# Two fronts of a transformer kernel: keys and values unflipped, mean from a running sum, probabilities scaled on ScalarE

### Which function is being tuned?

```python
u = _rmsnorm(h, norm_g[i]) @ w_in[i]
a_val, a_glu, a_z, q, k, v, b_z = jnp.split(u, offs, axis=-1)
# convolution: 31 taps, then LayerNorm over channels, swish, gate
a = a_val * sigmoid(a_glu)
y = depthwise_conv(a, conv_w) + conv_b
mu = jnp.mean(y, axis=-1, keepdims=True)
xc = y - mu
y = xc * rsqrt(jnp.mean(xc * xc, axis=-1, keepdims=True) + EPS) * cln_g + cln_b
ya = silu(y) * silu(a_z)
# attention: relative bias inside a band of 128, a sink logit per head
s = q @ k.T * 64 ** -0.5 + bias_band
m = jnp.maximum(jnp.max(s, axis=-1), sink)
e = jnp.exp(s - m)
pr = e / (jnp.sum(e, axis=-1) + jnp.exp(sink - m))
yb = (pr @ v) * silu(b_z)
h = h + jnp.concatenate([ya, yb], axis=-1) @ w_out[i]
```

### What was edited?

In the front, the transposed keys and values are no longer multiplied by a reversed identity: keys are copied from their SBUF tile by ScalarE, values are transposed once, and the bias is read with falling addresses. The sum over the eight channel blocks of the convolution is kept by VectorE in PSUM, block by block, and TensorE sums it over the partitions with one matmul where it had eight. The probabilities are multiplied by the reciprocal of their sum in four ScalarE activations, where VectorE had one instruction; VectorE keeps the reciprocal. In the second block, eight matmuls whose result isn't used read their moving operand with other steps.

```diff
@@ phase_front, scalar
+                def normed(h):
+                    s = st[:, h % 3, :]
+                    act.wait_ge(*fr["over"](h + 1))
+                    for x in range(4):
+                        ins = act.activation(sm[:, x, 0:T], sm[:, x, 0:T], ACT.Copy, scale=s[:, 24 + x:25 + x])
+                    ins.then_inc(fr["normed"].sem, 1)
...
                     if m == 7:
+                        act.wait_ge(ev_done.sem, u0 + SLOTS.index(("k", 1)) + 3)
+                        for x in range(2):
+                            for e in range(2):
+                                ins = act.activation(keysT[DH * e:DH * e + DH, x:x + 3:2, :], k_s[DH * x:DH * x + DH, :, :], ACT.Copy)
+                        ins.then_inc(fr["k_read"].sem, 1)
+                    if m == 8:
                         act.wait_ge(*fr["tok"](1))
-                        act.activation(tok_s[:, :, :, :], ps[:, 2:4, :], ACT.Copy).then_inc(fr["tok_read"].sem, 1)
-                        act.wait_ge(*fr["tok_read"](1))
-                    if m == 8:
-                        act.wait_ge(*fr["turned"](1))
-                        act.activation(v_tok[:, :, :], ps[:, 4, :], ACT.Copy).then_inc(fr["v_read"].sem, 1)
-                        act.activation(keysT[:, :, :], ps[:, 2:4, :], ACT.Copy).then_inc(fr["k_read"].sem, 1)
+                        act.activation(v_tok[:, :, :], ps[:, 2, :], ACT.Copy).then_inc(fr["v_read"].sem, 1)
                         put_sink(0)
+                        act.wait_ge(*fr["y_first"](1))
+                        act.activation(ps[:, 7, T:2 * T], y_ln[:, 0, :], ACT.Copy).then_inc(fr["sum_first"].sem, 1)
                     h, x = (m - 9) // 4, (m - 9) % 4
                     if x == 2 and 0 <= h < PAIRS:
                         exps(h)
+                    if x == 3 and 0 <= h < PAIRS:
+                        normed(h)
@@ phase_front, vector
                             ins = v.scalar_tensor_tensor(y_ln[:, cc, :], taps, w, y, ALU.mult, ALU.add)
-                            if cc == CB - 1:
-                                ins.then_inc(fr["conv"].sem, 1)
-                                v.wait_ge(*fr["conv"](1))
+                            if cc == 0:
+                                ins.then_inc(fr["y_first"].sem, 1)
+                                v.wait_ge(*fr["y_first"](1))
+                                continue
+                            link(ins)
+                            if cc == 1:
+                                v.wait_ge(*fr["sum_first"](1))
                             else:
-                                link(ins)
+                                v.wait_ge(*fr["hi"](cc - 1))
+                            if cc < CB - 1:
+                                link(v.tensor_tensor(ps[:, 7, T:2 * T], ps[:, 7, T:2 * T], y_ln[:, cc, :], ALU.add))
+                            else:
+                                v.tensor_tensor(y_sum[:, :], ps[:, 7, T:2 * T], y_ln[:, cc, :], ALU.add).then_inc(fr["y_sum"].sem, 1)
...
-                        both = bass.AP(tensor=rows.tensor, offset=rows.offset, ap=[dims[0], [P, 2], [1, T]])
+                        both = bass.AP(tensor=rows.tensor, offset=rows.offset + T - 1, ap=[dims[0], [P, 2], [-1, T]])
...
-                def normed(h):
+                def over(h):
                     s = st[:, h % 3, :]
                     v.wait_ge(*fr["exps"](h + 1))
-                    link(v.reciprocal(s[:, 24:28], s[:, 12:16]))
-                    v.tensor_tensor(sm[:, :, 0:T], sm[:, :, 0:T], spread(s[:, 24:28], T, 2), ALU.mult).then_inc(fr["normed"].sem, 1)
+                    v.reciprocal(s[:, 24:28], s[:, 12:16]).then_inc(fr["over"].sem, 1)
...
                     if x == 1 and 0 <= h < PAIRS:
-                        normed(h)
+                        over(h)
@@ phase_front, tensor
                 def mean():
-                    pe.wait_ge(*fr["conv"](1))
-                    for c in range(CB):
-                        mm = pe.matmul(ps[:, 5, 0:T], ones[:, :], y_ln[:, c, :], start=c == 0, stop=c == CB - 1)
-                    mm.then_inc(fr["mean"].sem, 1)
+                    pe.wait_ge(*fr["y_sum"](1))
+                    pe.matmul(ps[:, 5, 0:T], ones[:, :], y_sum[:, :], start=True, stop=True).then_inc(fr["mean"].sem, 1)
...
                     if m == 6:
-                        pe.wait_ge(ev_done.sem, u0 + 5 + 3)
-                        for x, src in enumerate((v_s, k_s)):
-                            for c in range(2):
-                                for t in range(2):
-                                    mm = pe.transpose(ps[:, 2 + x, t * T + c * P:t * T + c * P + P], src[:, c, t * P:t * P + P], ident[:, :])
+                        pe.wait_ge(ev_done.sem, u0 + SLOTS.index(("v", 1)) + 3)
+                        for c in range(2):
+                            for t in range(2):
+                                mm = pe.transpose(ps[:, 2, t * T + c * P:t * T + c * P + P], v_s[:, c, t * P:t * P + P], ident[:, :])
                         mm.then_inc(fr["tok"].sem, 1)
-                    if m == 7:
-                        pe.wait_ge(*fr["tok_read"](1))
-                        pe.wait_ge(*fr["flip_in"](16))
-                        for t in range(2):
-                            pe.matmul(ps[:, 4, t * T:t * T + T], flip_eye[:, :], tok_s[:, 0, 1 - t, :], start=True, stop=True)
-                        for j in range(KV_HEADS):
-                            for t in range(2):
-                                keys = tok_s[:, 1, 1 - t, DH * j:DH * j + DH]
-                                for e in range(2):
-                                    dst = ps[DH * e:DH * e + DH, 2 + j // 2, (j % 2) * T + t * P:(j % 2) * T + t * P + P]
-                                    mm = pe.matmul(dst, keys, flip_eye[:, :], start=True, stop=True)
-                        mm.then_inc(fr["turned"].sem, 1)
@@ phase_within, tensor
-                keep_running(pe, u_next, 8, 2)
+                row = whi[:, u_next % RING, 0:2 * 512]
+                for step in (1, 1, 2, 2, 0, 0, -1, -1):
+                    moving = bass.AP(tensor=row.tensor, offset=row.offset + (511 if step < 0 else 0), ap=[list(row.ap[0]), [step, 512]])
+                    pe.matmul(ps[:, 2, :], whi[:, u_next % RING, 0:P], moving, start=True, stop=True)
```

More of the change, by code:

```diff
@@ L467, in program @@
         v_s = place("v_s", [P, 2, T], at=arena + 1600)
-        tok_s = place("tok_s", [P, 2, 2, T], at=arena + 1088)
         y_sq = place("y_sq", [P, 4, T], at=arena + 1088)
+        y_sum = place("y_sum", [P, T], at=arena + 11528)
         bias_t = place("bias_t", [P, 2, 2, BAND], at=arena + 2112)
-        flip_eye = place("flip_eye", [P, P], at=arena + 3648)
         y_ln = place("y_ln", [P, CB, T], at=arena + 4096)
@@ L480, in program @@
         att_keysT = [place(f"keysT{x}", [P, KV_HEADS, T], at=area + x * KB * 2 * T + 8 * P) for x in range(2)]
-        fr_counts = {"flip_in": 16, "p_in": 16, "p_hi": 1, "p_lo": 1, "gate": 24, "gated": 24, "conv": 1,
-                     "tok": 1, "tok_read": 1, "turned": 1, "v_read": 1, "k_read": 1,
+        fr_counts = {"p_in": 16, "p_hi": 1, "p_lo": 1, "gate": 24, "gated": 24, "y_first": 1, "sum_first": 1, "y_sum": 1,
+                     "tok": 1, "v_read": 1, "k_read": 1,
                      "sink": 8, "scores": 8, "biased": 8, "top": 8, "neg": 8, "exps": 8, "probsT": 8, "probsT_read": 8,
-                     "out": 8, "normed": 8, "mixed": 8, "hi": 8, "lo": 8,
+                     "out": 8, "over": 8, "normed": 8, "mixed": 8, "hi": 8, "lo": 8,
                      "mean": 1, "centred": 1, "y_sq": 2, "var_mm": 2, "var": 1, "dev": 1, "inv": 1, "scaled": 1,
@@ L541, in _ @@
                     if m == 2:
-                        sp.dma_start(flip_eye[:, :], consts[3, :, :]).then_inc(fr["flip_in"].sem, 16)
                         if l == 0:
@@ L854, in scores @@
                         pe.wait_ge(*fr["k_read"](1))
+                        pe.wait_ge(*fr["v_read"](1))
                     for qb in range(2):
@@ L870, in values @@
                     pe.wait_ge(*fr["probsT_read"](h + 1))
-                    if h == 0:
-                        pe.wait_ge(*fr["v_read"](1))
-                    else:
+                    if h:
                         pe.wait_ge(*fr["mixed"](h))
@@ L2415, in _lay_out @@
     lora[:, 1], lora[0:32, 2] = x["rwkv_g2_2"][0][:P], x["rwkv_g2_2"][0][P:]
-    consts = np.zeros((4, P, P), np.float32)
+    consts = np.zeros((3, P, P), np.float32)
     consts[0] = np.eye(P)
     consts[1] = 1.0
-    consts[3] = np.eye(P)[::-1]
     consts[2, :DH, :DH] = consts[2, DH:, DH:] = 1.0
```

### What did one profiled run look like?

The page is one execution under the profiler, slowest core; times in us unless marked ns, Lnnn a source line. Parts: engine busy times, 40 slices in busy tenths (PEclk is TensorE's granted clock), DMA queues, the critical chain, the costliest instruction groups (busy, mean ns, idle before and its releaser), DMA issues.

```text
span 2219.8 us, 38544 instructions
## 1 busy us (share of the span) xinstructions
PE 2182.6 (98%) x14466; PEld 1904.6 (86%) x14466; DVE 1708.4 (77%) x2875; ACT 1070.4 (48%) x1429; POOL 545.2 (25%) x225
## 2 busy tenths in 40 slices
PE   7999999999999999999999999999999999999997
PEld 6888888888888888899999887888888888888886
DVE  7699778885899588788888666888888884447887
ACT  5455464444555564556645534444444443333454
POOL 4676641018677530210002312100000000000001
PEclk9999999999999999999999999999999999999999
DMA  7455445555555355554445300555555555555564
GB/s 255 170 182 185 148 166 187 190 189 191 185 169 183 137 186 190 187 188 171 155 173 188 100 7 17 208 190 189 189 185 185 185 184 188 188 189 190 189 210 169
DMA packets 69319, 384.88 MB, mean 173 GB/s; under 512 B 15120, under 2 KB 23056, under 8 KB 24272
## 3 DMA queue, kind: packets, MB, share of 16 engines
q1 hardware_dynamic: 69200, 383.22, 49.3%
HBM read 380.02 MB, written 3.18 MB: 173 GB/s over the span
## 4 chain that ended last, share of the span: by engine, by line
PE 70%; POOL 14%; issue 12%; DVE 2%; ACT 1%; DMA 1%; SPq 0%; POOLq 0%; DVEq 0%; ACTq 0%
PE ps L259 33%; PE ps L260 18%; POOL low L241 13%; PE ps L247 4%; PE ps L248 3%; PE ps L249 3%; PE ps L262 2%; DMA raw<-weights_dram 1%; PE ps L1865 1%; PE ps L1917 0%; PE ps L1909 0%; PE ps L1717 0%; PE ps L1854 0%; PE ps L298 0%; PE ps L1926 0%
## 5 line engine op out<-in xcount | busy, mean ns | idle before, releaser
L259 PE MATMUL ps<-opA,whi 128*128 128x512 f32 x2460 | 871.3, 394 | 0.0
L260 PE MATMUL ps<-opA,low 128*128 128x256 f32 x2624 | 706.6, 279 | 0.2 <-DVE opA L987 0.2
L229 ACT ACTIVATE whi<-raw 128x2048 fp32r<-128x2048 f32 x346 | 660.3, 1909 | 75.8 <-DMA raw<-weights_dram 74.4
L234 DVE TENSOR_TENSOR low<-raw,whi 128x2048 fp32r<-128x2048 f32 x252 | 584.0, 2318 | 67.4 <-ACT whi L229 51.6
L259 PEld LDWEIGHTS ps<-opA,whi 128*128 128x128 f32 x2460 | 461.0, 187 | 106.2 <-issue 3.2
L241 POOL TENSOR_TENSOR low<-raw,whi 128x2048 fp32r<-128x2048 f32 x95 | 436.6, 4609 | 421.7 <-ACT whi L229 395.2
L259 PE MATMUL ps<-opB,whi 128*128 128x512 f32 x1380 | 493.9, 397 | 14.4 <-DVE opB L418 12.0
L260 PEld LDWEIGHTS ps<-opA,low 128*128 128x128 f32 x2624 | 491.9, 187 | 14.5 <-DVE opA L987 0.5
L260 PE MATMUL ps<-opB,low 128*128 128x256 f32 x1472 | 397.3, 280 | 0.0
L259 PEld LDWEIGHTS ps<-opB,whi 128*128 128x128 f32 x1380 | 259.7, 188 | 77.9 <-DVE low L412 10.5
L268 ACT ACTIVATE crossed<-ps 128x256 f32<-128x256 f32 x168 | 64.4, 383 | 491.2 <-PE ps L262 491.0
(11 more groups left out here) (397 smaller groups left out, 2626.1 us busy)
## 6 DMA issues: line engine op xcount, KB each, us to landing
raw<-weights_dram SPq DMA_DIRECT2D x350, 1024.0 KB, 4.8
bias_t<-table_dram SPq DMA_DIRECT2D x16, 384.0 KB, 5.9
hT<-xT_dram SPq DMA_DIRECT2D x4, 512.0 KB, 9.1
out_dram<-hT SPq DMA_DIRECT2D x3, 512.0 KB, 2.8
lora_g<-lora_dram SPq DMA_DIRECT2D x1, 1024.0 KB, 5.1
p_in<-pT_dram SPq DMA_DIRECT2D x2, 256.0 KB, 5.1
lora_wa<-lora_dram SPq DMA_DIRECT2D x1, 512.0 KB, 5.7
chunk_mats_dram<-compact SPq DMA_DIRECT2D x4, 128.0 KB, 3.7
```

Of the source, the lines that this page charges most:

```text
L229: act.activation(whi[:, v % RING, :], raw[:, v % RING, :], ACT.Copy).then_inc(hi_done.sem, 1)
L234: v_.tensor_tensor(wlo(v % RING, 0, width), raw[:, v % RING, 0:width], whi[:, v % RING, 0:width].bitcast(F32), ALU.subtract).then_inc(lo_d ...
L259: pe.matmul(*cross, start=start, stop=False)
L260: mm = pe.matmul(ps[:, b, 0:T], wlo(s, w0, w0 + P), op[:, k, 0:T], start=False, stop=False)
```

### How fast was the old version?

| | |
|---|---|
| time, median of 3 runs | 2222.76 us (2221.79 to 2223.66) |
| time of the profiled execution | 2221.58 us |
| its span | 2219.8 us |
| granted TensorE clock, mean | 0.998 |
| TensorE matmuls busy | 2182.6 us, 98% |
| VectorE busy | 1708.4 us, 77% |
| ScalarE busy | 1070.4 us, 48% |
| GpSimd busy | 545.2 us, 25% |
| DMA | 384.88 MB, mean 173 GB/s |

### What happened to the run time?

Change in run time: +1.0%.

| | before | after |
|---|---|---|
| time, median | 2223.01 us (2221.79 to 2223.66) | 2245.82 us (2244.45 to 2250.67) |
| time of the profiled execution | 2221.58 us | 2250.67 us |
| its span | 2219.8 us | 2248.9 us |
| granted clock, mean | 0.998 | 0.992 |

The changed kernel is slower: ratio 1.0105, 95% interval 1.0089 to 1.0121. Its profiled execution is the slowest of its four; the others ran at a mean clock of 0.994 to 0.995.

The account below looks back on a forecast made before the run. The prediction took TensorE to bound the two fronts. From 2222.8 us it subtracted 16 us of savings and added 34 us of waits, giving 2241, taken as 2240 us, range 2229 to 2250.

Parts of the forecast that it names:

- TensorE bounds the fronts, so work taken off it counts in full: Both fronts: TensorE, 98% busy, loses column sums, flips and transposes, about 6.7 us per layer; with the column-sum wait, 16 us.
- The wait before the column sums: TensorE's wait before the convolution's column sums, 1.3 us per layer, was counted as saved.
- The end of the scaling: ScalarE's four activations, behind the split that ran 169.97 to 171.87 us, spaced 0.4 to 0.5 us, end near 173.6 us.
- 14 waits of some 2.4 us, 34 us; the last pair escapes: TensorE stands still before the transposes in seven head pairs of two layers; the last pair has no convolution beside it.
- VectorE's saved 1.2 us don't shorten the path through the softmax: Front, softmax path: the 1.2 us VectorE saves by giving up the division does not make the scaling earlier.
- The strongest way to the other side: ScalarE reaches the scaling before the transposes are due, leaving only savings: 2207 us; chance of any faster outcome 0.08.

### Why was the prediction right, and what its sum left out?

The main cause of the measured outcome: the four activations that scale the probabilities stand in ScalarE's program behind a split of weights, the rounding of a weight unit to its high part, which takes 1.90 us. So they end about 2.2 us after TensorE is ready to transpose the probabilities. TensorE, the engine that bounds the fronts, waits 14 times, 30.1 us together, and its clock falls behind some of the waits. With the same activations put ahead of the split the kernel took 2214.03 us, where the whole change took 2245.82 us and the kernel before 2223.01 us.

- **TensorE bounds the fronts, so work taken off it counts in full: 16 us saved.** Right for the work. Seven column sums, the flips and four transposes per layer are 13.4 us in both layers. Between the whole change and the kernel with the scaling alone moved, the traces differ by 13.9 us where the second block begins (1274.8 against 1288.7 us), with as many falls of the clock in each; the medians differ by 17.0 us, with 3.1 us of that unexplained.
- **The wait before the column sums, 1.3 us per layer, booked as saved.** The prediction gave no reason for it, and left out that VectorE's running sum adds an operation of 0.42 us just ahead of the column sum. With the scaling back on VectorE the wait grew to 3.5 us over both layers, and the gain was 11 us. With the scaling on ScalarE ahead of the split it was gone, though TensorE waited only 0.4 us at the transposes. So the booking came true mainly because VectorE's division, 1.22 us, no longer stood ahead of the last convolution taps. In the changed kernel TensorE's own wait just before it, 2.2 us, would have covered this one of up to 1.8 us too.
- **The end of the scaling.** Forecast 3.6 us behind the start of the split; measured 3.5 us (146.97 to 150.46 us). The spacing was guessed at 0.4 to 0.5 us from an activation of 567 ns that also had a bias pointer; one took 493 ns and the four 1.69 us, so 0.40 us apart. The Trainium skill, "ScalarE: Activation LUTs", section "What ACT_TABLE_LOAD costs", gives 186 ns plus 0.833 ns per element, 93 ns more per pointer operand and an overlap of 93 ns; for 256 elements and one pointer that is an estimate of 492 ns each and 0.40 us apart. The trace agrees.
- **14 waits of some 2.4 us, 34 us; the last pair escapes.** Right. The profile shows 14 waits of up to 2.2 us, and a period of four units grew by 2.4 us, from 25.6 to 28.0 us, where the clock held. With half of the activations the waits fell to at most 1.4 us each and the kernel to 2228.55 us.
- **VectorE's saved 1.2 us don't shorten the path through the softmax.** Right. That path now goes from VectorE's eviction of a unit through the tanh and the split to the scaling on ScalarE. VectorE idled 2.75 and 2.92 us in a period, mostly because TensorE was later. But the relief was of use elsewhere: most of the wait at the column sum went by it.
- **The strongest way to the other side: the tanh and the split run earlier, and the scaling is ready in time.** It did not happen: the tanh began 1.26 us before TensorE's last matmul of the unit, in the kernel before (169.65 and 170.91 us) and in the changed one (146.65 and 147.91 us), and the split 0.3 us behind the tanh in both.
- **The missed term: TensorE's clock.** The sum, 2241 us, had TensorE come back from its waits at full speed. In the profiled execution the granted clock fell to 0.50 for some 3.5 us behind 7 of the 14 waits, and matmuls took 0.63 us where they take 0.39; such a period took 29.6 instead of 28.0 us, 1.6 us more. Seven are 11 us, and for this execution 14 x 2.4 + 11 - 16 = 28.6 us, against 29.1 us measured in the span; another such fall, of an estimated 1.7 us, lies in the second block, at 1290 us, far from any line of the fronts, and with it the sum is about 1 us high. The other executions had less of it: their mean clock was 0.994 to 0.995 against 0.992, and the median is 22.8 us above the kernel before, 5 us more than waits and savings make. The range held in part by luck: seven falls put the profiled execution at 2250.67 us, just past its upper end of 2250, and by the same 1.6 us each, an estimate for falls behind all 14 waits adds 22 us to 2240. The two levels are those that the Trainium skill names in "TensorE: Matmul & The Clock Gate", section "What's actually happening": 1.2 and 2.4 GHz. The trace agrees: the lower level reads 0.50 and the upper one 1.00.

What remains open is which waits are followed by the lower clock. In the changed kernel seven of 14 were, and in the kernel with the scaling alone moved six of 14. Among these waits the length doesn't decide it: in the changed kernel twelve lasted 2.2 us and five of them were followed, while the two shortest, 1.87 us, both were. The cause of the fall at 1290 us is open too. The kernel with the scaling back on VectorE showed one at 1250 us, without any long wait in its fronts; and the second block's eight changed matmuls ran only at 1364 us in the changed kernel, behind the fall, so they didn't bring it about.

### What carries over to other kernels?

When a step moves to an idler engine, read its place in that engine's program before its price: what stands in front of it, and when the consumer is due. An engine that is 49% busy can still be late each time; here two blocks of the same program swapped were worth 32 us. And give the freed engine's time a value only where somebody waits for it: VectorE got back more than a microsecond per pair of heads, and only once per layer, at the column sum of the convolution, was TensorE waiting for it. When a wait is booked as saved, name what makes its engine earlier.

### What did the runs show of the hardware?

- Waits of TensorE of 1.9 to 2.2 us, in the middle of an otherwise gapless stretch, were followed by some 3.5 us at half the granted clock in 7 of 14 cases, and in 6 of 14 in a second kernel; with 14 waits of 1.1 to 1.4 us, and with 12 of 0.4 us, the profiled executions showed none in the fronts. A shorter wait thus paid more than its length: 0.8 us less per wait, 11.1 us in all, gave 17.3 us.
- Reading the bias with falling addresses cost VectorE nothing: the fp32 operation on 128x512 elements took 680 ns, before 682 ns (medians of 32).
